# A two-layer hybrid encoder: the residual stream held by features, the expert gather one pass ahead, memory values one per recurrence step

## The diff under test

- `x` becomes `xT`, with features on the partitions. The input comes and the output leaves in this order. The projections that add to `x` and the expert scatter produce it directly.
- ScalarE multiplies `xT` by the gain into `xnT`. The factor of each token is applied later, where the products are evacuated. The squares are summed on GpSimd over the chunks and by matmuls with ones over the partitions, and for the router by matmuls with ones over all eight chunks.
- The transposes of `x` and of the memory go. Before the router, 16 transposes of `xT` (`turn_back`) make the token rows that the expert gather reads.
- The attention bias comes from memory already placed; VectorE adds it where it added the band mask, and the matmuls with `anti` go. GpSimd adds the band to the bias.
- The memory rows are normalized on GpSimd.
- Small parameters come in two packed loads a layer. The layer loop is unrolled and the barrier goes.
- The gather of an expert pass is done in the pass before it, between the up and the down projections.
- The four memory value products are put one in each of the last three recurrence steps and one behind them.

```diff
-            with pe.Fori(0, DEPTH) as l:
...
-                def turn_x(name, src, k):
-
-                    for t in range(TT):
-                        pe.wait_ge(normed, 2 * k + t + 1)
-                        for g in range(2):
-                            b = fill("v")
-                            for q in range(4):
-                                mm = pe.transpose(b[:, q * P:(q + 1) * P], src[:, t, (4 * g + q) * P:(4 * g + q + 1) * P], ident)
-                            end("v", mm, name)
-
...
+                            if turned_from and q == 0 and ch % 2 == 0:
+                                pe.wait_ge(turned_from[0], turned_from[1] + ch // 2 + 1)
...
+                def sums_over_features(src, with_columns):
+
+                    b = fill("a")
+                    for ch in range(2):
+                        mm = pe.matmul(b[:, 0:T], ones, src[:, ch, :], start=ch == 0, stop=ch == 1)
+                    if with_columns:
+                        for t in range(TT):
+                            for ch in range(2):
+                                mm = pe.matmul(b[:, T + t:T + t + 1], src[:, ch, t * P:(t + 1) * P], ones[:, 0:1], start=ch == 0, stop=ch == 1)
+                    end("a", mm)
+
...
-                turn_x("xnT", xn, 0)
-                need("xnT")
...
-                turn_x("memT", mem_n, 1)
...
                     for t in range(TT):
-                        o = b[:, t * T:(t + 1) * T]
-                        pe.matmul(o, aqkT[r0:r0 + HD, h // 2, t * P:(t + 1) * P], aqkT[r0:r0 + HD, 2 + h // 2, :], start=True, stop=False)
-                        mm = pe.matmul(o, anti, bias[:, t, h, :], start=False, stop=True)
...
+                            r = slice(par * HD, (par + 1) * HD)
+                            mm = pe.matmul(pair[par][:, t * T:(t + 1) * T], aqkT[r, f, t * P:(t + 1) * P], aqkT[r, 2 + f, :], start=True, stop=True)
+                            if t:
+                                end("v", mm, f"ascore{2 * f + par}")
                 memory_keys(0, 0)
 
-                pe.wait_ge(g_ready, 1)
+                pe.wait_ge(mix.g_ready, 1)
...
+                        memory_values(*pieces[s - 1])
...
-                memory_values(0, 1)
-                memory_values(1, 0)
...
-                memory_values(1, 1)
...
                 for n in range(2):
...
-                turn_x("xnT", xn, 2)
-                need("xnT")
+                    for f in (0, 2):
+                        feature_major(U_OUT + n, f, yT, "v", f"x_mix{2 * n + f // 2}")
...
-                        feature_major(U_MQ + n, f, xnT, "a", "memQ")
+                        feature_major(U_MQ + n, f, xnT, "a", "memQ", None if n or f else (mix.turned, 0))
+                    if n == 0:
+                        pe.wait_ge(mix.summed, 3)
+                        b = fill("v")
+                        sq = by_chunk(xnf)
+                        for t in range(TT):
+                            for ch in range(2):
+                                mm = pe.matmul(b[:, t:t + 1], sq[:, ch, t * P:(t + 1) * P], ones[:, 0:1], start=ch == 0, stop=ch == 1)
+                        end("v", mm)
...
+                def turn_back(g):
+
                     for t in range(TT):
-                        token_major(U_MO + n, t, attT, "v", f"x_mem{n}{t}")
-
-
-                turn_x("xnT", xn, 3)
-                need("xnT")
+                        b = fill("a")
+                        for q in range(4):
+                            mm = pe.transpose(b[:, q * P:(q + 1) * P], xT[:, 4 * g + q, t * P:(t + 1) * P], ident)
+                        end("a", mm)
+
+                need("x_mem1")
+                turn_back(0)
+                pe.wait_ge(mix.router_ready, 1)
+                pair = [fill("v"), fill("v", 1)]
+                for ch in range(DC):
+                    if ch % 2 == 0:
+                        need(f"x_mem{ch // 2}")
+                    for t in range(TT):
+                        pe.matmul(pair[t][:, 0:36], xT[:, ch, t * P:(t + 1) * P], router_w[:, ch, :], start=ch == 0, stop=ch == DC - 1)
+                sq = by_chunk(xnf)
+                for ch in range(DC):
+                    if ch % 2 == 0:
+                        pe.wait_ge(mix.squares, 9 + ch // 2)
+                    for t in range(TT):
+                        mm = pe.matmul(pair[t][:, 36:37], sq[:, ch, t * P:(t + 1) * P], ones[:, 0:1], start=ch == 0, stop=ch == DC - 1)
+                        if ch == DC - 1:
+                            end("v", mm)
+                turn_back(1)
...
+                def gather(waited):
+
                     for g in range(2):
                         for q in range(4):
                             for t in range(TT):
-                                mm = pe.matmul(bank[g][:, q * P:(q + 1) * P], xn_by_row[:, t, 4 * g + q, :], sel[:, t, :],
+                                mm = pe.matmul(bank[g][:, q * P:(q + 1) * P], xn_by_chunk[:, t, 4 * g + q, :], sel[:, t, :],
                                                start=t == 0, stop=t == TT - 1)
-                        mm.then_inc(gathered[g], 1)
...
+                gather(False)
...
+                    pe.wait_ge(moe.sel_built, it + 1)
+                    gather(True)
...
+                    for i in range(4):
+                        pe.wait_ge(moe.y_ready[i // 2], it)
+                        if i < 2:
+                            pe.wait_ge(moe.xg_ready[i], it + 1)
+                        for q in range(2):
+                            ch = 2 * i + q
+                            mm = pe.matmul(bank[(0, 1, 2, 5)[i]][:, q * T:(q + 1) * T], y_e[:, ch * P:(ch + 1) * P],
+                                           selwT.rearrange("p t k -> p (t k)"), start=True, stop=True)
+                        mm.then_inc(moe.scattered[i], 1)
...
-                pe.drain().then_inc(layer_done, 1)
-                pe.wait_ge(layer_go, l + 1)
...
+                v.tensor_scalar(col_rstd[:, 0, :], b[:, 0:TT], EPS, None, ALU.add).then_inc(mix.means, 1)
+                n_in[0] += 1
+                v.wait_ge(mix.rstds, 3)
+                v.sem_inc(mix.vec_evac, 1)
                 scores(False)
...
+            def turn(i, k, sem):
+
+                for ch in (2 * i, 2 * i + 1):
+                    ins = s.mul(xnT[:, ch, :], xT[:, ch, :], gains[:, k, ch:ch + 1])
+                ins.then_inc(sem, 1)
+
+            def square(i, src, junk, sem):
+
+                part = slice(512 * i, 512 * (i + 1))
+                s.activation(junk[:, part], src[:, part], ACT.Square, scale=D ** -0.5).then_inc(sem, 1)
...
-            with s.Fori(0, DEPTH) as l:
...
+                    turn(i, MIX + l + 1, x_turned)
+                for i in range(4):
+                    square(i, xTf, xnf, x_squares)
...
+                def sums(junk, sem, at):
+
+                    part = lambda i: junk[:, 512 * i:512 * (i + 1)]
+                    g.wait_ge(sem, at + 2)
+                    own(g.tensor_tensor(part(0), part(0), part(1), ALU.add))
+                    g.wait_ge(sem, at + 3)
+                    own(g.tensor_tensor(part(0), part(0), part(2), ALU.add))
+                    g.wait_ge(sem, at + 4)
+                    g.tensor_tensor(part(0), part(0), part(3), ALU.add).then_inc(mix.summed, 1)
...
+                to_rstd(row_rstd[:, :], mix.rstds)
...
-                g.wait_ge(ret_var, 1)
-                g.tensor_tensor(stat[:, 0:8], stat[:, 8:16], mhalf[:, 0:8], ALU.pow).then_inc(ret_rstd, 1)
-                g.wait_ge(inv0_ready, 2)
+                for t in range(TT):
+                    g.tensor_tensor(bias[:, t], bias[:, t], again(c("band"), NH), ALU.add).then_inc(mix.bias_ready, 1)
+                g.wait_ge(*done["mem_means"])
+                to_rstd(mem_rstd, mix.rstds)
+                g.wait_ge(mix.rstds, 2)
+                for k in range(2):
+                    part = slice(4 * k, 4 * k + 4)
+                    own(g.tensor_tensor(mem_raw[:, part], mem_raw[:, part], again(mem_rstd, 4), ALU.mult))
+                    g.tensor_tensor(memT[:, part], mem_raw[:, part], wide(gains[:, MEM_KV + l, part], T), ALU.mult).then_inc(mix.mem_ready, 1)
...
-                for k in range(4):
-                    param(conv_w[:, k, :], lay("gdn_conv_w")[:, k, :].rearrange("l (c p) -> p (l c)", p=P))
...
+            for i in range(4):
+                sp.dma_start(xTf[:, 512 * i:512 * (i + 1)], a["x"][:, 512 * i:512 * (i + 1)]).then_inc(x_in[i], 16)
+                if i == 0:
+                    sp.dma_start(gains[:], a["gains"]).then_inc(gains_in, 16)
...
+                sp.dma_start(ring_params, a["ring_params"][l]).then_inc(mix.params_in, 16)
+                sp.dma_start(kept[:], a["kept_params"][l]).then_inc(mix.params_in, 16)
+                if l > 0:
+                    sp.wait_ge(before_it.selw_built, NQ * further + (NQ + 1))
+                sp.dma_start(m1[:, :], a["mem"]).then_inc(mix.mem_in, 16)
```

(221 more changed lines are left out.)

733 lines of the change are left out of this document (337 added, 396 removed).

## The program it belongs to

```python
for l in range(DEPTH):
    h = rmsnorm(x, mix_norm_g[l])
    proj = h @ w_in[l]                       # 1024 x 3088
    ...
    y_a = neighbourhood_attention(qa, ka, va, na_rpb[l])
    ...
    y_b = retention_mixer(qb, kb, vb, gb, ret_norm_g[l])
    y_c = multiscale_pool(p_c, pool_w[l], pool_scale[l])
    y_d = gated_deltanet_mixer(p_d[..., :3 * W], p_d[..., 3 * W:], p_ab, gdn_conv_w[l], ...)
    x = x + jnp.concatenate([y_a, y_b, y_c, y_d], axis=-1) @ w_out[l]
    x = x + memory_cross_attention(rmsnorm(x, mem_q_norm_g[l]), rmsnorm(mem, mem_kv_norm_g[l]),
                                   mem_w_q[l], mem_w_k[l], mem_w_v[l], mem_w_o[l])
    x = x + hierarchical_moe(rmsnorm(x, ffn_norm_g[l]), w_group[l], b_group[l], w_router[l],
                             b_router[l], w_gate[l], w_up[l], w_down[l])
return rmsnorm(x, final_norm_g)
```

## Baseline

| | us |
|---|---|
| median of 3 runs | 1726.13 |
| lowest and highest | 1725.93, 1728.39 |
| the profiled execution's own time | 1729.95 |
| its span in the profile | 1728.2 |
| TensorE matmul busy | 1331.1 (77%) |
| VectorE busy | 364.6 (21%), 847 instructions |
| ScalarE busy | 221.9 (13%), 421 instructions |
| GpSimd busy | 43.9 (3%), 39 instructions |
| DMA, mean over the span | 280 GB/s, 483.74 MB |

### Its profile

How to read it: one execution, slowest core, us unless ns; L and a number is a source line. 1 busy time by engine, 2 the same in 40 slices (tenths; PEclk the granted TensorE clock), 3 DMA queues, 4 the chain that set the end, 5 groups by cost and what they waited for, 6 DMA issues and landing times.

```text
span 1728.2 us, 21445 instructions
## 1 busy us (share of the span) xinstructions
PE 1331.1 (77%) x9080; PEld 772.3 (45%) x9080; DVE 364.6 (21%) x847; ACT 221.9 (13%) x421; POOL 43.9 (3%) x39
## 2 busy tenths in 40 slices
PE   6999989986676675677589998989676766775764
PEld 5567845743331332233174787456433322331331
DVE  1345531222110111011013547112301110111011
ACT  1222200201110010011102212002010100110011
POOL 0001100000000000000000011000000000000000
PEclk9999989988878888878889999999788888888887
DMA  8931115534999999999966211345279999999995
GB/s 217 310 119 50 52 51 193 199 141 193 421 422 422 422 422 422 422 421 422 382 156 242 98 59 43 127 143 217 97 298 420 422 422 422 421 422 422 422 422 218
DMA packets 120250, 483.74 MB, mean 280 GB/s; under 512 B 36592, under 2 KB 36720, under 8 KB 70640
## 3 DMA queue, kind: packets, MB, share of 16 engines
q1 hardware_dynamic: 120176, 482.71, 70.6%
HBM read 481.64 MB, written 1.05 MB: 279 GB/s over the span
## 4 chain that ended last, share of the span: by engine, by line
PE 43%; DMA 39%; issue 12%; DVE 4%; SPq 2%; DVEq 0%; ACT 0%; POOL 0%; POOLq 0%
DMA ring<-in_w_down 23%; DMA ring<-in_w_up 15%; PE bank L370 11%; PE bank L361 8%; PE bank L772 5%; PE bank L570 4%; PE bank L741 4%; PE bank L755 2%; PE bank L783 2%; SPq L1498 1%; PE bank L352 1%; PE bank L715 1%; PE bank L405 1%; PE bank L440 1%; PE bank L441 1%
## 5 line engine op out<-in xcount | busy, mean ns | idle before, releaser
L755 PE MATMUL bank<-ring,m 128*32 128x512 f32 x2048 | 262.2, 666 | 116.0 <-DMA ring<-in_w_up 116.0
L772 PE MATMUL bank<-ring,m 128*32 128x512 f32 x1024 | 174.0, 842 | 117.2 <-DMA ring<-in_w_down 117.2
L755 PEld LDWEIGHTS bank<-ring,m 128*32 128x32 f32 x2048 | 73.5, 121 | 292.4 <-issue 292.4
L741 PE MATMUL bank<-m,xn 128*128 128x128 f32 x512 | 126.4, 426 | 45.0 <-DVE m L1188 45.0
L772 PEld LDWEIGHTS bank<-ring,m 128*32 128x32 f32 x1024 | 46.4, 147 | 232.7 <-issue 232.7
L741 PEld LDWEIGHTS bank<-m,xn 128*128 128x128 f32 x512 | 123.4, 335 | 56.8 <-DVE m L1188 56.8
L361 PE MATMUL bank<-xnT,ring 128*128 128x256 f32 x576 | 131.2, 391 | 5.9 <-DVE xnT L838 3.6
L361 PEld LDWEIGHTS bank<-xnT,ring 128*128 128x128 f32 x576 | 113.0, 197 | 24.4 <-DVE xnT L838 3.1
L370 PE MATMUL bank<-ring 128*128 128x512 f32 x256 | 115.1, 610 | 0.0
L1200 DVE TENSOR_TENSOR x<-x,bank 128x512 f32<-128x512 f32 x64 | 44.0, 688 | 335.0 <-PE bank L783 335.0
L1195 DVE TENSOR_TENSOR m<-m,bank 128x512 f32<-128x512 f32 x16 | 11.0, 688 | 373.4 <-PE bank L755 373.4
(11 more groups left out here) (279 smaller groups left out, 1112.1 us busy)
## 6 DMA issues: line engine op xcount, KB each, us to landing
ring<-in_w_up SPq DMA_DIRECT2D x64, 2048.0 KB, 30.2
ring<-in_w_gate SPq DMA_DIRECT2D x64, 2048.0 KB, 25.9
ring<-in_w_down SPq DMA_DIRECT2D x64, 2048.0 KB, 23.6
ring<-in_w_in SPq DMA_DIRECT2D x12, 2048.0 KB, 15.5
ring<-in_mem_w_k SPq DMA_DIRECT2D x4, 2048.0 KB, 8.6
ring<-in_mem_w_v SPq DMA_DIRECT2D x4, 2048.0 KB, 7.9
ring<-in_w_out SPq DMA_DIRECT2D x4, 2048.0 KB, 8.7
ring<-in_mem_w_q SPq DMA_DIRECT2D x4, 2048.0 KB, 7.7
```

Of the source, the lines that this page charges most:

```text
L741: mm = pe.matmul(bank[g][:, q * P:(q + 1) * P], xn_by_row[:, t, 4 * g + q, :], sel[:, t, :], start=t == 0, stop=t == TT - 1)
L755: mm = pe.matmul(bank[3 + part][e * SLOTS:(e + 1) * SLOTS, :], xg[:, ch, e * SLOTS:(e + 1) * SLOTS], w[e // 2][:, e % 2, q * DE:(q + 1) * ...
L772: mm = pe.matmul(bank[6 + n][e * SLOTS:(e + 1) * SLOTS, :], hidT[:, c4, e * SLOTS:(e + 1) * SLOTS], w[e // 2][:, e % 2, at:at + 512], star ...
```

## Measured

The kernel now needs 0.56% more time.

The changed kernel takes 1736.2 us (median of 4 runs, 1734.21 to 1737.84), the kernel before 1726.03 us (median of 4 runs). The ratio is 1.0056, with a 95% interval from 1.0037 to 1.0074: slower by about 10 us.

A forecast was written before the change was run, and what follows sets the result against it. DMA bounds the untouched expert stages; outside them TensorE is busy nearly all the time. Boundary 13, start 5, two layers of 14 and tail 0 sum to 46, less 2 for clock: 44 us, so 1682 us, from 1668 to 1702.

The forecast's parts named there:

- the strongest way to a slower kernel: GpSimd's new work ahead of the delta mixer's root holds TensorE 25 to 30 us a layer, about 1738 us; slower 0.04.
- The tail: End of the kernel: predicted change 0.
- The mixers: Two mixer stages: fewer matmuls and handovers, together about 14 us less a layer.
- Bias matmuls of the scores: Attention scores in each mixer: the bias matmuls go, about 3.5 us.
- Between the memory output and the gather: Ahead of the gather: 3.69 us of transposes go, a squares pass comes, routing arithmetic shortens; about 2 us gained.
- The pass over the squares: Ahead of the gather: a second pass for the squares is added, as long as the router's 7.06 us.
- Memory values, one per recurrence step: Mixer recurrence: memory values spread over it fill its waits, 2 us.
- The boundary: Between layers 0 and 1: no barrier, first projection near 863 instead of 875.84 us, so 13 us less.
- The start: Before the first projection: five slow loads of gains and the first norm go, 5 us.
- The handover from the first output projection to the memory query: In each mixer: about 8 us from add to memory query becomes almost nothing, less 2 us for one-column sums.
- A lower granted clock in denser stages: Denser stages get a lower granted clock, taking 2 us off the gain.
- The expert stages: Two thirds of the span, not touched: DMA share 1.01 at 422 GB/s, weights the same bytes.

## Looking back

### Why the prediction was wrong

The main cause of the measured time is five powers of -0.5 on GpSimd, each over 256 or 258 columns and 41 us long. With the square root moved to ScalarE and the reciprocal to VectorE, and all else as changed, the kernel took 1652.8 us instead of 1736.2. Of the 83.4 us, about 40 us stand at the end (with the last root made a multiplication, which leaves out the final normalization, the kernel took 1695.7 us), and 21 and 23 us in the two mixers, by the stage lengths of the traces. The rest of the change saves 73 us against the 1726 us before, more than the 44 us that were predicted. The two together give the 10 us of loss.

- **The price of a wide root: the step that failed.** The prediction saw that GpSimd takes 256-column roots ahead of the delta mixer, named it as the strongest way to a slower kernel and put that at about 1738 us, but gave it 4 chances in 100. It priced an instruction at the page's mean, 43.9 us over 39, that is 1.1 us, or three times that. The mean hid the width. The 1738 us lies beside the measured 1736 by luck: it put the whole loss into the mixers and none at the end, at a price of about 3 us an instruction. The path was another, too. It named the root of the delta mixer (16 columns). VectorE waited 5.5 us for that root in the first layer, TensorE not at all; TensorE waited for the memory's sum of squares and for the scaled memory. The trace of the kernel before has the same operation at three widths (GpSimd's powers on the tile `dsm`, and those of the norm, by line):

```profile
L1412 POOL TENSOR_TENSOR dsm<-dsm,mhalf x2: 2899/2900/2900, 114.5 to 971.8; 128x16 f32<-128x16 f32 x2
L1415 POOL TENSOR_TENSOR dsm<-dsm,mhalf x2: 1637/1637/1637, 154.6 to 1011.9; 128x8 f32<-128x8 f32 x2
```

```profile
L1406 POOL TENSOR_TENSOR rstd<-ss,mhalf x8: 695/696/700, 9.0 to 1227.3; 128x2 f32<-128x2 f32 x8
```

  Two, 8 and 16 columns take 0.70, 1.64 and 2.90 us: (2.90 - 0.70) / 14 = 0.157 us a column, and for 256 columns 0.70 + 254 x 0.157 = 40.6 us. These rows price the root at 40.6 us, and 41.1 us were measured. In the kernel before, with one such unused root added ahead of the last one, it took 41.12 us; with the last root of the changed kernel made a multiplication over the same columns, the instruction took 0.61 us. The change turned a root of 2 numbers a partition into one of 256, because with features on the partitions every partition needs the factor of every token.
- **The tail was put at no change.** It grew from 16.9 to 57.2 us, all of it the root; with the root as a multiplication it is 1695.1 - 1678.4 = 16.7 us. The forecast of no change holds for everything but the root. Even at the prediction's own three times 1.1 us the end would have looked harmless.
- **The mixers were to give 14 us each.** They gave 5.7 and 3.4 us. TensorE waits on GpSimd 17.0 us in the first layer and 15.5 in the second (10.0 and 5.5), and pays again after each wait, because its granted clock has fallen. The memory keys take 7.17 us without the wide roots, at a clock of 1.00, and 9.99 us behind the 7 us wait, at 0.72:

```profile
128.00:139.00 11.00, 10.66 (x41) 9.00 (x41) 6.88 (x14) 3.16 (x12) 3.77 (x3) 0.72 0.00 0
```

  Without the wide roots a mixer is 26.9 and 26.6 us shorter than before, so the 14 us, too, were sized wrongly, on the low side. Along the first of them the 26.9 us come from the scores (6.9), the stretch with the memory values (5.2), the handover to the memory query (7.2), the way from the memory output to the gather (7.4) and 1.9 in between, less 1.7 lost ahead of the scores. The next points take them one by one.
- **Bias matmuls of the scores: predicted 3.5 us, measured 7.7 us.** In the kernel before the scores ran from 109.92 to 119.84 us, 16 instructions of 64 rows in pairs with 16 of 128 rows, each pair 0.63 us from start to start:

```profile
109.92 0.67 PE L440 MATMUL bank<-m 64*128 64x256 f32 x2
110.52 0.70 PE L441 MATMUL bank<-ring,const 128*128 128x256 f32 x2
111.15 0.70 PE L440 MATMUL bank<-m 64*128 64x256 f32 x2
...
119.84 7.07 PE L361 MATMUL bank<-ring 128*128 128x256 f32 x32
```

  In the changed kernel, and with the roots off GpSimd, they take 2.3 us, behind a wait of 0.8 us that was not there before, so 6.9 us are left:

```profile
108.31 2.32 PE L470 MATMUL bank<-m 64*128 64x256 f32 x16 [0.82 <-DVE conv_in L992]
```

  The change also orders them so that the two heads of a pair, on different row halves, follow each other: 16 instructions in 2.3 us, 0.14 us each. By the starts above, the eight bias pairs were 5.0 us; the other 2.7 us would then be the order of the rest. That is an estimate from the rows; no run separates the two.
- **Between the memory output and the gather: predicted 2 us, measured 7.4 us** (26.6 us before, 19.2 us with the roots off GpSimd). The router is the same 32 instructions, 7.04 us before and 3.66 us now. The prediction took the 7 us for their price; it was the price at half the clock. The pass over the squares, expected as long as those 7 us, took 5.5 us. The stretch of the router in the kernel before, and around it without the wide roots (length, busy PE, PEld, DVE, ACT, POOL, clock, DMA share, GB/s):

```profile
375.00:380.00 5.00, 3.88 (x17) 3.48 (x18) 3.64 (x6) 0.00 (x0) 0.00 (x0) 0.50 0.75 308
380.00:387.00 7.00, 6.84 (x32) 6.70 (x32) 0.06 (x1) 0.00 (x0) 0.00 (x0) 0.50 0.01 4
```

```profile
348.00:352.00 4.00, 4.00 (x37) 3.92 (x36) 0.69 (x1) 0.63 (x1) 0.00 (x0) 1.00 0.66 213
352.00:358.00 6.00, 6.00 (x40) 6.00 (x40) 0.00 (x0) 0.00 (x0) 0.00 (x0) 0.68 0.51 210
```

  A granted clock of 0.50 is 1.2 GHz, 1.00 is 2.4 GHz. Before, TensorE stood idle 3.4 us for the norm ahead of the transposes of `x`, and the transposes and the router ran at 0.50. Now the router follows the projection without a gap. The Trainium skill, "TensorE: Matmul & The Clock Gate", section "What's actually happening", has these two levels, the lower one after idleness, and the trace agrees: 7.04 against 3.66 us for the same instructions, the slow ones behind the 3.4 us gap. A gap is not the only thing that the clock fell behind here: in the one-column sums after the router it was 0.68, and 0.50 in the changed kernel, with TensorE busy throughout. The transposes did not go either. Sixteen of `xT` stand there now, but 8 of them take 1.0 and 8 take 1.9 us, where the 16 of `x` took 3.7.
- **Memory values, one per recurrence step: predicted 2 us, measured 5 us.** From the transposes of the decayed queries to the end of the first output projection the kernel before took 285.0 - 209.2 = 75.8 us, the changed one 290.9 - 220.1 = 70.7 us: the right way and undersized, as far as this stretch, which holds more than the memory values, can tell.
- **What held.** The boundary was to give 13 us: 17.5 to 3.5 us is 13.9. The start was to give 5: 4.4, though the first 32 instructions then took 9.0 us there, against 7.07 in the second layer. The handover from the first output projection to the memory query, put at about 8 us less 2 for new sums, went from 7.2 us to none, with 0.8 us for the sums.
- **A lower granted clock in denser stages: 2 us taken off.** No run shows this term: with the roots off GpSimd the clock over a whole execution was 0.88 to 0.89, as before (0.88).
- **The expert stages were put at no change.** They stayed at the DMA limit, 1.01 at 421 GB/s, with 2.5 us less in each. Nearly all of that lies ahead of the stage's first new load of weights, which was issued about 12 us after the first gather began, and about 10 us in the changed kernel; from that load to the last scatter of layer 0 it is 447.9 and 447.4 us. So by these rows the gather one pass ahead saved next to nothing under the DMA limit; no run takes it out alone.

### What to carry to other kernels

When a change of layout widens an operation that was tiny, look up what that operation costs by the column, not what its engine's instructions cost on average: the kernel before usually has it at two or three widths. Take a power or root over many columns off GpSimd; a square root on ScalarE in the evacuation that is there anyway, and a reciprocal on VectorE, took 0.47 us (as the evacuation without it, beside a table load of 1.28) and 1.75 us here for 256 columns. A root at the end of a kernel is paid in full. A removed idle gap ahead of short matmuls can be worth more than its own length: here 3.4 us of waiting went, and the router behind it, at a granted clock of 1.00 instead of 0.50, gave as much again. Read the price of a matmul together with the clock of its stretch.

### What the runs showed of the hardware

- A power on GpSimd costs 0.16 us a column of 128 float32, from 2 to 258 columns (0.70 us for 2 columns, 41.1 for 256, 41.5 for 258). A multiplication over 256 columns with the same operands takes 0.61 us, 67 times less, and an addition over 512 columns 1.27 us, where VectorE takes 0.69. The Trainium skill, "GPSIMD Engine Reference", section "Engine selection", puts GpSimd's two-input elementwise operations at about half of VectorE's rate. For the addition the traces agree (1.27 against 0.69 us). The power took 41.1 us for half as many columns, and none ran on VectorE.
- VectorE's reciprocal costs more than its product, too: 1.75 us for 256 columns, against 0.43 us for a 256-column product of two tensors.
- Sixteen fp32 matmul instructions of 64 rows by 256 columns on alternating row halves ran in 2.32 us, 0.14 us each, and the 32 instructions of a 128-row projection of the same width took 7.17 us, 0.22 each.
